# The front of a hybrid block: the order of the two token halves, and where the turned tokens wait for their scales

## The edit

Half 1 (tokens 512 to 1023) is loaded, scaled, turned and multiplied first. Its four tiles are loaded ahead of all the `w_ada` blocks of that queue, and the third and fourth query weights ahead of the late tiles. Its eight turns stand right behind the first weighing; ScalarE and VectorE copy the turned blocks unscaled into the unused places of half 0's high and low parts, and the scale and shift are applied from there once `mod` is known, by ScalarE for the high part and for three of the eight blocks' full values, by VectorE for the other five. VectorE scales all the token tiles (before, ScalarE scaled the first four). Block 7 of `w_ada` is weighed by TensorE instead of VectorE, in two parts, and three matmuls without use of their result ahead of `total(0)` are gone. GpSimd's first gate weights wait for eight raised blocks instead of sixteen.

```diff
+        raw_of = lambda k: unused[k // 4][:, 2 * (k % 4):2 * (k % 4) + 2, 0:BANK // 2]
+        half_of, tile_of = (lambda n: 1 - n // KD), (lambda p: (p + 4) % NT)
+        STATE_BY_ACT = (2, 5, 7)
 
-        by_pe, by_dve = (0, 2, 3, 5), (1, 4, 6, 7)
+        by_pe, by_dve = (0, 2, 3, 5, 7), (1, 4, 6)
...
-            for n in range(4):
-                sp.dma_start(x_sb[:, n, :], g.x[0, n * P:(n + 1) * P, :]).then_inc(x_in[n], 16)
-                if n == 0:
+            for p in range(4):
+                i = tile_of(p)
+                sp.dma_start(x_sb[:, i, :], g.x[0, i * P:(i + 1) * P, :]).then_inc(x_in[p], 16)
+                if p == 0:
                     sp.dma_start(g.const[:, 0:P], g.const_dram[:, 0:P]).then_inc(id_in, 16)
-                if n < 3:
-                    sp.dma_start(ada[:, 4 + n, :], g.w_ada[0, (4 + n) * P:(5 + n) * P, 0:2 * D]).then_inc(ada_in[4 + n], 16)
+            for k in (4, 5, 6):
+                sp.dma_start(ada[:, k, :], g.w_ada[0, k * P:(k + 1) * P, 0:2 * D]).then_inc(ada_in[k], 16)
             for part in range(2):
                 sp.dma_start(columns_of(ada[:, KD - 1], part), columns_of(g.w_ada[0, (KD - 1) * P:KD * P, 0:2 * D], part)).then_inc(last_in[part], 16)
             for b in range(2):
                 sp.dma_start(w32[:, 0, :, b * P:(b + 1) * P], win[:, :, C_QI + b * P:C_QI + (b + 1) * P]).then_inc(q_in[b], 16)
-            for i in range(4, NT):
-                sp.dma_start(x_sb[:, i, :], g.x[0, i * P:(i + 1) * P, :]).then_inc(x_in[i], 16)
             sp.dma_start(w32[:, 1], win[:, :, C_QI + UNIT:C_QI + 2 * UNIT]).then_inc(q_in[2], 16)
+            for p in range(4, NT):
+                i = tile_of(p)
+                sp.dma_start(x_sb[:, i, :], g.x[0, i * P:(i + 1) * P, :]).then_inc(x_in[p], 16)
...
+            def weigh(k, part):
+                pe.wait_ge(last_in[part] if k == KD - 1 else ada_in[k], 16)
+                for n in range(2):
+                    for j in range(4 * part, 4 * part + 4):
+                        nc.tensor.matmul(sums_at(n, j), ada[:, k, n * D + j * P:n * D + (j + 1) * P], g.sc_col[:, k:k + 1].broadcast_to([P, P]),
+                                         start=(k == by_pe[0] and j % 4 == 0), stop=False, skip_group_check=True)
+
             pe.wait_ge(silu, 1)
-            for m, k in enumerate(by_pe):
-                pe.wait_ge(ada_in[k], 16)
-                for n in range(2):
-                    for j in range(KD):
-                        nc.tensor.matmul(sums_at(n, j), ada[:, k, n * D + j * P:n * D + (j + 1) * P], g.sc_col[:, k:k + 1].broadcast_to([P, P]),
-                                         start=(m == 0 and j % 4 == 0), stop=False, skip_group_check=True)
-            pe.wait_ge(summed, 5)
-            for n in range(3):
-                nc.tensor.matmul(bank(n), ada[:, 0, 0:P], ada[:, 0, 0:BANK], start=True, stop=True)
-            total(0)
+            for part in range(2):
+                weigh(0, part)
             for n in range(KD):
                 turn(n)
-                if n == 1:
-                    total(1)
-                if n >= 3:
-                    if n == 3:
-                        pe.wait_ge(q_half, 1)
-                    elif n == 7:
-                        pe.wait_ge(q_ready, 1)
-                    pe.wait_ge(lo_ok, n - 2)
-                    query(0, 0, n - 3)
+            for k in (2, 3, 5):
+                for part in range(2):
+                    weigh(k, part)
+            for part in range(2):
+                weigh(KD - 1, part)
+                total(part)
+
+            def first(m, k):
+                pe.wait_ge(lo_ok, k + 1)
+                return query(m, 1, k)
+
+            pe.wait_ge(q_half, 1)
+            for k in range(4):
+                first(0, k)
+            pe.wait_ge(q_ready, 1)
+            first(0, 4)
+            pe.wait_ge(q_ready, 2)
+            first(1, 0)
             for k in (5, 6, 7):
-                pe.wait_ge(lo_ok, k + 1)
-                last = query(0, 0, k)
+                last = first(0, k)
+                if k < 7:
+                    first(1, k - 4)
             last.then_inc(q_mm, 1)
-            for m in (1, 2, 3):
-                if m == 2:
+            for k in range(3, KD):
+                last = first(1, k)
+            last.then_inc(q_mm, 1)
+            pe.wait_ge(mod_ok, 2)
+            pe.wait_ge(q_ready, 3)
+            for k in range(KD):
+                last = query(2, 1, k)
+                if k == 5:
                     for n in range(4):
                         turn(KD + n)
-                pe.wait_ge(q_ready, m + 1)
-                pe.wait_ge(mod_ok, 2)
-                for k in range(KD):
-                    last = query(m, 0, k)
-                    if m == 2 and k % 2:
-                        turn(KD + 4 + k // 2)
-                last.then_inc(q_mm, 1)
+            last.then_inc(q_mm, 1)
+            pe.wait_ge(q_ready, 4)
+            for k in range(KD):
+                last = query(3, 1, k)
+                if k % 2:
+                    turn(KD + 4 + k // 2)
+            last.then_inc(q_mm, 1)
             for m in range(4):
-                pe.wait_ge(*((hi_act, (13 + m) // 2) if m % 2 else (h_ok, 13 + m)))
+                pe.wait_ge(*((hi_act, KD + (5 + m) // 2) if m % 2 else (h_ok, 5 + m)))
                 for k in range(KD):
                     if m == 0:
                         pe.wait_ge(lo_ok, KD + k + 1)
-                    last = query(m, 1, k)
+                    last = query(m, 0, k)
                 last.then_inc(q_mm, 1)
...
+            def keep_raw(n):
+                act.wait_ge(turned, n + 1)
+                nc.scalar.copy(raw_of(n), halves_of(bank(n % 4))).then_inc(raw_act, 1)
+
+            def scaled_by(to, of, k):
+                return nc.scalar.activation(to, of, ACT.Identity, bias=mod[:, k:k + 1], scale=g1[:, k:k + 1])
+
+            def high_of_raw(k):
+                if k % 4 == 0:
+                    act.wait_ge(g1_ok, k // 4 + 1)
+                if k == 0:
+                    act.wait_ge(raw_act, KD // 2)
+                    act.wait_ge(raw_dve, KD // 2)
+                if k in STATE_BY_ACT:
+                    scaled_by(halves_of(h32[:, 1, k]), raw_of(k), k)
+                scaled_by(halves_of(g.h_hi[:, k, BANK:T]), raw_of(k), k).then_inc(hi_act, 1)
+
             def raised(n):
-                k, half = n % KD, n // KD
+                k = n - KD
                 act.wait_ge(turned, n + 1)
-                if half == 0 and k % 4 == 0:
-                    act.wait_ge(g1_ok, k // 4 + 1)
-                nc.scalar.activation(h32[:, half, k], bank(n % 4), ACT.Identity, bias=mod[:, k:k + 1], scale=g1[:, k:k + 1]).then_inc(h_ok, 1)
+                if k == 0:
+                    act.wait_ge(lo_ok, KD)
+                scaled_by(h32[:, 0, k], bank(n % 4), k).then_inc(h_ok, 1)
                 if k % 2:
-                    nc.scalar.activation(g.h_hi[:, k, half * BANK:(half + 1) * BANK], bank(n % 4), ACT.Identity, bias=mod[:, k:k + 1], scale=g1[:, k:k + 1]).then_inc(hi_act, 1)
-
-            def shrunk(i):
-                act.wait_ge(inv_ok, i + 1)
-                nc.scalar.activation(x_sb[:, i, :], x_sb[:, i, :], ACT.Copy, scale=inv[:, i:i + 1]).then_inc(scaled, 1)
-
-            for i in range(4):
-                square(i)
-                rooted(i)
-                shrunk(i)
+                    scaled_by(g.h_hi[:, k, 0:BANK], bank(n % 4), k).then_inc(hi_act, 1)
+
...
+            def keep_raw(n):
+                dve.wait_ge(turned, n + 1)
+                nc.vector.tensor_copy(raw_of(n), halves_of(bank(n % 4))).then_inc(raw_dve, 1)
 
...
+            for part in range(2):
+                weigh(0, part)
+            tokens_scaled(0)
+            for n in range(1, KD, 2):
+                keep_raw(n)
+            for m in (1, 2):
                 for part in range(2):
                     weigh(m, part)
             modulation(0)
             low_q(0, slice(0, 4), q_half)
-            for n in range(KD + 1):
-                if n < KD:
-                    high(n)
-                if n:
-                    low(n - 1)
-                if n == 2:
-                    modulation(1)
-                if n == 3:
-                    low_q(0, slice(4, KD))
+            state(0)
+            low_of_raw(0)
+            state(1)
+            low_of_raw(1)
+            modulation(1)
+            low_of_raw(2)
+            state(3)
+            low_q(0, slice(4, KD))
+            low_of_raw(3)
+            state(4)
+            low_of_raw(4)
             low_q(1)
-            for i in range(4, NT):
-                spread(i)
-                if i > 4:
-                    inverse(i - 1)
-            inverse(NT - 1)
+            low_of_raw(5)
+            state(6)
+            low_of_raw(6)
+            low_of_raw(7)
             low_q(2)
-            for n in range(KD, 2 * KD + 1):
-                if n < 2 * KD:
-                    high(n)
```

(150 more changed lines are left out.)

## What the kernel has to compute

```python
mod = silu(c) @ w_ada[l] + b_ada[l]                 # one row: shift, scale, gate, 1024 each
shift, scale, gate = split(mod, 3)
h = rms_norm(x, norm_g[l]) * (1.0 + scale) + shift  # x is 1024 tokens x 1024 channels
proj = h @ w_in[l]                                  # among the columns: qi, 512 index queries
...
dots = einsum('bqhd,bsd->bqhs', qi, k_idx)          # index scores, then the top 256 keys
score = einsum('bqh,bqhs->bqs', wi, relu(dots))
...
out = (ga * ya + gb * yb) @ w_out[l]                # ya: delta rule, yb: attention on those keys
return rms_norm(x + gate * out, final_g)
```

## Where the time went without the edit

| what | before |
| --- | --- |
| median of three runs | 1418.21 us (1416.53 to 1418.24) |
| the profiled execution, its time and its span | 1416.26 us, 1414.2 us |
| TensorE (PE) busy | 1378.6 us, 97% |
| VectorE (DVE) busy | 917.9 us, 65% |
| ScalarE (ACT) busy | 717.5 us, 51% |
| GpSimd (POOL) busy | 601.9 us, 43% |
| granted TensorE clock, mean | 0.992 of full speed |
| TensorE share of the chain that ended last | 61% |

### Profiler output for the unedited kernel

One profiled execution on the slowest core, in us unless ns is written; L12 is line 12 of the kernel. 1 busy time (PEld: TensorE's weight loads), 2 busy tenths in 40 slices (PEclk: granted clock), 3 DMA queues, 4 the chain that ended last, 5 costly groups with the idle time before them and its releaser, 6 DMA issues.

```text
span 1414.2 us, 27055 instructions
## 1 busy us (share of the span) xinstructions
PE 1378.6 (97%) x10296; PEld 844.3 (60%) x10304; DVE 917.9 (65%) x1954; ACT 717.5 (51%) x1521; POOL 601.9 (43%) x717
## 2 busy tenths in 40 slices
PE   7899999999999999999999999999999999999997
PEld 6545994444444556666666666654446878844444
DVE  3869877777433577688778775546715777747344
ACT  4838777786442544565665663333115777701111
POOL 0083577778762433532532530003114777764000
PEclk9989999999999999999999999999999999999999
DMA  9410243333324221322322322437563000085122
GB/s 373 132 38 1 70 121 120 112 113 120 112 79 134 79 76 48 90 63 64 90 63 63 90 62 79 127 93 263 172 239 105 32 18 30 17 301 160 37 98 89
DMA packets 137642, 147.49 MB, mean 104 GB/s; under 512 B 16707, under 2 KB 109739, under 8 KB 135853
## 3 DMA queue, kind: packets, MB, share of 16 engines
q1 hardware_dynamic: 136668, 141.31, 31.8%
q10 hardware_dynamic: 720, 4.46, 0.8%
q0 software_dynamic: 128, 0.03, 0.0%
HBM read 114.40 MB, written 31.15 MB: 103 GB/s over the span
## 4 chain that ended last, share of the span: by engine, by line
PE 61%; DVE 3%; ACT 1%; issue 1%; POOL 1%; DMA 0%; SPq 0%; DVEq 0%; ACTq 0%; POOLq 0%
PE ps L94 16%; PE ps L96 16%; PE ps L95 16%; PE ps L2385 2%; DVE g_yq L1569 1%; PE ps L1849 1%; PE ps L1973 1%; PE ps L1887 1%; PE ps L1957 1%; PE ps L1956 1%; PE ps L1972 1%; PE ps L1952 1%; PE ps L1905 1%; PE ps L1931 1%; PE ps L1925 1%
## 5 line engine op out<-in xcount | busy, mean ns | idle before, releaser
L94 PE MATMUL ps<-g_h_hi,g_piece_hi 128*128 128x512 f16 x544 | 207.0, 380 | 1.6 <-PEq L2596 1.6
L95 PE MATMUL ps<-g_h_lo,g_piece_hi 128*128 128x512 f16 x544 | 206.4, 379 | 0.0
L96 PE MATMUL ps<-g_h_hi,g_piece_lo 128*128 128x512 f16 x544 | 206.4, 379 | 0.0
L1334 POOL TENSOR_TENSOR g_shared<-g_shared 128x120 f32<-128x120 f32 (+14 forms) x120 | 56.2, 468 | 179.5 <-DMA g_shared<-diagonal_blocks 168.9
L946 DVE TENSOR_SCALAR_CACHE_REDUCE a_ada<-a_ada,a_s_all 128x896 bf16<-128x896 f32 (+1 forms) x124 | 113.1, 969 | 1.0
L1569 DVE SCALAR_TENSOR_TENSOR g_yq<-e_raw,g_taps,g_yq 128x1024 f32<-128x1024 f32 x60 | 92.4, 1540 | 18.4 <-ACT g_yq L1398 16.5
L94 PE MATMUL ps<-g_o,g_h_hi 128*128 128x128 f16 (+2 forms) x424 | 101.4, 266 | 1.7 <-DVE l_b L2506 1.6
L96 PE MATMUL ps<-g_o,g_h_lo 128*128 128x128 f16 (+2 forms) x424 | 101.4, 266 | 0.4
L95 PE MATMUL ps<-g_o,g_h_hi 128*128 128x128 f16 (+2 forms) x416 | 98.3, 264 | 0.0
L96 PEld LDWEIGHTS ps<-g_h_hi,g_piece_lo 128*128 128x128 bf16 x544 | 53.3, 98 | 64.4 <-issue 0.4
L94 PEld LDWEIGHTS ps<-g_h_hi,g_piece_hi 128*128 128x128 f16 x544 | 53.4, 98 | 53.5 <-issue 2.3
(11 more groups left out here) (431 smaller groups left out, 4053.5 us busy)
## 6 DMA issues: line engine op xcount, KB each, us to landing
a_w<-in_w_in SPq DMA_DIRECT2D x17, 1024.0 KB, 5.7
g_piece<-in_w_in SPq DMA_DIRECT2D x34, 512.0 KB, 4.0
channel_gates<-a_ada SPq DMA_DIRECT2D x48, 256.0 KB, 2.2
g_shared<-diagonal_blocks SPq DMA_DIRECT2D x32, 256.0 KB
a_ada<-in_w_ada ACTq DMA_DIRECT2D x4, 1024.0 KB, 9.4
a_x<-in_x SPq DMA_DIRECT2D x8, 512.0 KB, 9.2
delta_gate<-a_ada SPq DMA_DIRECT2D x16, 256.0 KB, 2.5
g_shared<-sums_by_head SPq DMA_DIRECT2D x8, 512.0 KB, 4.1
```

Source lines behind the costliest of these rows:

```text
L94: pe.matmul(out, a_hi, b_hi, start=first, stop=False)
L95: pe.matmul(out, a_hi, b_lo, start=False, stop=False)
L96: return pe.matmul(out, a_lo, b_hi, start=False, stop=last)
L1334: nc.gpsimd.tensor_tensor(part, table[:, j, :, j + 1:BASE], tc[:, :, j:j + 1].broadcast_to([P, NT, left]), ALU.mult).then_inc(sub, 1)
```

## Timing with the edit

Slower: a run takes 0.69% more time than it did.

| what | before | after |
| --- | --- | --- |
| median | 1416.4 us (8 runs) | 1424.95 us (8 runs, 1422.59 to 1432.37) |
| ratio of after to before, with its 95% interval | | 1.0069 (1.0047 to 1.0092) |
| the profiled execution, its time and its span | 1416.26 us, 1414.2 us | 1424.66 us, 1422.6 us |

The kernel became slower: the medians differ by 8.5 us, 0.60%, the two profiled spans by 8.4 us. The ratio in the table is on record from all executions and is not the quotient of the two medians. Most kernels here have some executions about 5 to 8 us above their others, at a mean granted clock lower by some 0.005 (two of the eight after the change; five of the twelve with TensorE's wait filled, whose other seven have a median of 1422.15 us).

What follows compares the result with a forecast made beforehand. TensorE's front was taken as bound by waits. Modulation 7.4 us late, mostly regained, would end queries near 79.8, one later; index scores some 2 us late, passed to the end, gave 1419.7 us, range 1415.0 to 1423.5.

Steps and rivals of the forecast that it cites:

- The stretch: TensorE's front, up to the end of the index queries: bound by waits, idling 6.5 us in all before the change.
- the late modulation: First modulation on VectorE would come near 39.6 us, 7.4 later than before; the second near 43.3.
- when the tiles come: Fourth token tile, behind as many bytes as the second before (squared at 18.84); scaled tiles ready near 21.4 us.
- how much is given back: After the modulation, queries (31.2) and other turns (3.5) follow with about 1.8 us of waits, ending near 79.8, one later.
- eight turns 3.5: TensorE's eight turns behind the wait for scaled tiles would take 3.5 us, as four took 1.97.
- some 2 us behind: VectorE, copying wider queries ahead of the token sums, begins index scores some 2 us behind 94.85; passed to the end.
- The stated way to be slower: Fourth token tile lands near 22 us and each microsecond is passed on, giving 1423 us.

## Review

### Why the prediction was wrong

The forecast was 1419.7 us, 1.5 above the 1418.21 of the kernel before; 1424.95 was measured, 8.5 above the 1416.4 of the runs beside it. The stretch and the late modulation were named rightly. Two steps failed: one term of the sum was too small (the turns on TensorE), and one was left out (VectorE's wait for GpSimd ahead of the index scores).

**The main cause of the loss**: the eight turns (TensorE's transposes of the half that now comes first) need four scaled token tiles, which were ready at 21.93 us, and the change put them in TensorE's list ahead of the weighings of blocks 2, 3, 5 and 7. TensorE takes its list in order, so it stood idle for 7.20 us from 14.8, and the first modulation came at 42.63 us instead of 32.21. With the turns alone moved behind the weighings of blocks 2 and 3 the modulation came at 32.78 and the kernel took 1414.18 us, 10.8 less than the changed one and 2.5 below the kernel before, though that last step is within the uncertainty of the comparison (ratio 0.9955 to 1.0004). The lateness cost more than the whole loss; without it, no loss is left. The forecast had this wait: it put the modulation 7.4 us late and expected nearly all of that to be given back. What it had wrong are the two terms below.

**Right: when the tiles come.** The prediction put the scaled tiles near 21.4, because the fourth tile would lie behind as many bytes as the second tile did before, which was squared at 18.84. The fourth landed near 18.8 (14.3 us behind its issue at 4.48), was squared at 18.84 and was ready at 21.93. TensorE's wait began at 14.8 and not near 12.3, because the first weighing took 6.33 us and not a third of the 12.83 that three took before; as the turns waited for the tiles, that changed nothing behind it.

**Right: how much is given back.** The prediction gave the waiting queries about 1.8 us of gaps; the trace has 1.54 (0.78, 0.52 and 0.24). From the first modulation to the end of the queries it had 6.4 of 7.4 us given back; measured, 6.3 of 10.4, so that the queries ended 4.1 later, at 82.89 instead of 78.80.

**Wrong, a mis-sized term: "eight turns 3.5".** That was the price of a turn in a stretch where TensorE had been busy. Behind the idle stretch the granted clock was 0.50, 1.2 GHz, from about 17 to 27 us, and the turns took 6.31. With eight matmuls put into the wait, the clock stayed at 1.00, the turns took 3.71, the modulation came 2.5 us earlier and the kernel took 1422.82 us, 2.1 less. The Trainium skill ("TensorE: Matmul & The Clock Gate", Part 1) says that an idle array falls to half its clock and that a busy one has the full clock; this trace agrees, and here the 0.50 outlasted the idle time by some 5 us. The 2.8 us that the turns took beyond their price are most of the 3.1 between the end of the queries as forecast (79.8) and as measured (82.89); the tiles, 0.5 later than forecast, are the rest.

**Wrong, a term left out: VectorE "some 2 us behind" at the first index score.** It was 8.2. The prediction saw that VectorE's token sums come later, but not whom they set off. Behind them GpSimd runs two long subtractions, 8.20 us in all. Before, these ran from 76.28 to 84.37, and VectorE was idle for 6.9 of those 8.1 us; after, they ran from 91.25 to 99.45, beside VectorE's small instructions on the way to the scores. Three of these took 2.60, 3.41 and 1.30 us, against 1.18, 0.41 and 0.21 before, and the second and third ended 0.1 us behind a GpSimd instruction each. With the two subtractions alone put behind the gate weights, the three took 1.15, 0.72 and 0.21, the first score came 3.8 us earlier, and the kernel took 1420.89 us, 4.1 less than the changed one. The Trainium skill ("SBUF — State Buffer", Who interferes with whom) says that VectorE and GpSimd share one pair of ports, that a cast or a tensor-scalar operation of VectorE can need it, and that whichever starts first then blocks the other to its end. The trace agrees: the same cast takes 0.41 or 3.41 us, by what GpSimd runs. That the port is the reason is the page's; the runs show the waiting and its end.

This second term does not come from the late modulation: with the turns moved, the casts still took 3.40 and 1.30. In the changed order VectorE's token sums start behind four wide query copies and behind the low parts of a half that is turned last, so they end only 2.7 us ahead of the start of TensorE's last key product (91.2 against 93.9), where they ended 13.6 ahead of it before (76.2 against 89.8). That this order is what put them so late is read from the traces; no run moved the sums alone.

Removed one at a time, the two terms gave back 2.1 and 4.1 us, 6.2 of the 7.0 between the forecast loss of 1.5 and the measured 8.5. No run removes just these two together.

**What the rest of the change is worth.** With the turns moved, the last key product started at 84.12 us, 5.7 earlier than before the change, but the first score came only 1.55 earlier. With the two subtractions moved as well, the first score came 5.4 earlier and the kernel took 1411.19 us, 0.41% below the kernel before (ratio 0.9938 to 0.9980). That gain arises behind the first modulation, which came at 32.7 there, 0.5 later than before the change. The change also took away three matmuls (2.84 us before) and moved block 7 to TensorE, and no run parts these from the order of the halves.

**The stated way to be slower** was a fourth tile that lands near 22; it landed near 18.8. The time lay beyond the range for the two terms above.

### What to carry to other kernels

When work is moved forward in an engine's list, look first for the arrival of its inputs and for what stands behind it in the same list. Here the wait of 7 us stood in front of two weighings whose data was already there and was paid in full, and TensorE paid 2.5 us more for the half clock behind the idle time. When a chain is delayed, follow it to the engine that it sets off next and ask beside which instructions of the others that will now run; a long GpSimd instruction that fell into VectorE's idle time can fall onto its small casts. The price of an operation read in a busy stretch holds only if the stretch it moves to is as busy.

### What the runs showed of the hardware that was not expected

- A small VectorE cast of 128x128, 0.21 us by itself, took 3.41 us beside a long GpSimd subtraction and ended 0.1 us behind it. Even before the change the first of the two casts took 0.41, and it ended at 92.45, 0.07 behind a GpSimd instruction.
- After the change the matmuls of the first weighing (8 to 15 us) took 421 ns at the median, as the turns did at a granted clock of 0.50; the same matmuls took 274 ns from 28 us on. Yet the profile gives a granted clock of 1.00 for that first stretch, so a row of 1.00 there does not mean the full pace. Why the two differ stays open.
- Around the first index scores TensorE's clock falls to 0.50 in every kernel here: from about 97 to 107 us before, 102 to 116 after. Those 14 us instead of 10 cost nothing by themselves: from the first score to the first gate product both kernels take 42.72 us. VectorE is busy for 39.7 of them in both; that it and not TensorE sets the pace there is read from this and not tested. In the profiled execution with both the turns and GpSimd's subtractions moved, the half clock lasted from about 94 to 120, and that stretch grew to 49.5.
